# Three per-head channel sums of an RWKV-7 layer: one fp32 product each, or two dense-format passes over a high and a low part

## Chip, cores and metric

One core of one Trainium2 chip. The metric is the device time of one execution in microseconds (us), the median of several executions; lower is better. TensorE multiplies, VectorE and ScalarE do the elementwise work and can read TensorE's results in PSUM, GpSimd does elementwise work in SBUF, SyncE issues most transfers.

## What is computed

One decoder layer over 512 tokens and 2048 channels: an RMS norm, one wide input projection, two token mixers side by side (sliding-window attention and RWKV-7 time mixing, 16 heads of 64 channels each), a gated merge, an output projection, and a SwiGLU FFN with a final norm. The change lies in the RWKV-7 mixer. Three of its steps sum over the 64 channels of a head, for every token:

```python
kk = (k * k_k).astype(f32).reshape(B, T, H, N)
kk = kk / jnp.maximum(jnp.sqrt(jnp.sum(kk * kk, axis=-1, keepdims=True)), 1e-12)    # sum 1
...
var = jnp.mean(jnp.square(y - mean), axis=-1, keepdims=True)                        # sum 3
y = ((y - mean) * lax.rsqrt(var + LNX_EPS)).reshape(B, T, C)
...
bonus = jnp.sum(r4 * k_mod.reshape(B, T, H, N) * r_k.astype(f32), axis=-1, keepdims=True)  # sum 2
```

## The kernel before, in words

Channels lie on the 128 partitions and the 512 tokens along the row, so a "tile" is 128 channels by 512 tokens. A dense tile of a projection is 16 steps (`KD`) of three TensorE matmuls each (`steps`, L1274 to L1276): high part of the weights by high part of the activations, high by low, low by high. High parts are made by ScalarE (`split`, L535 and L543: a copy of the fp32 data into the type `float32r`, which TensorE takes in one pass), low parts of weights by GpSimd (`low_part`, L497), each as fp32 minus high part. SyncE loads the weights of a tile two tiles ahead. The order on each engine is written out by hand, and semaphores join the engines.

The RWKV-7 stage runs once per pair of heads, 8 pairs (p = 0 to 7), each with 7 dense tiles: three "front" tiles (k, r, v of the pair, `front_tile`), and four gate tiles whose 64 steps are dealt out as filling (`fill(place)`, counts in `FILL`) between the small dependent products of the pair, so that TensorE has dense work while ScalarE and VectorE prepare the next small operand. At each `fill` VectorE and ScalarE also take over a finished gate tile (VectorE evacuates it, L1006 and L877; ScalarE applies the sigmoid and stores it, L662 to L666), at the place where its last step stands.

The three sums are products with a 128x128 block matrix of ones (`head_ones`, or `head_mean` = 1/64), 128x512 fp32 each:

- Sum 1 (L1414). VectorE squares `kkbuf` into `tmp1` (L1018, `ksq_ready`). TensorE runs it between front tiles 1 and 2. VectorE reads it at L1044, ScalarE takes the root (L686).
- Sum 2 (L1418). VectorE makes `tmp2` = r x r_k x k at L1047. TensorE runs the product after front tile 2 and `fill("prep")`, when `prep_ready` (L1056) has come; the transposes of `icl`, `kap` and `vbuf` follow (L1423), those of `vbuf` when VectorE has made `vbuf` by the shift at L1058 (L894, L896). VectorE reads the sum at L1062.
- Sum 3 (L1568), the last of the pair. `head_center` by `csum` (L1565, fp32) gives y - mean in bank R[0]; ScalarE copies it (L740) and squares it into `tmp1` (L741, `cen_read`), while TensorE does the two steps of `fill("center")`, the last of the pair's 64. After sum 3 TensorE goes on to front tile 0 of the next pair. VectorE's order here is: evacuate the last gate tile (in `fill("center")`, it waits for TensorE's last step of it), then wait for sum 3 and read it at L1151; then ScalarE's root (L744) and the end of the pair (L1153 to L1161). ScalarE's order: L741, then the split of a weight tile (which waits for the same gate tile), the sigmoid, then the root.

Of the kernel before, what the change touches and what calls it, by code (L numbers as in the profile page):

```python
# [29 lines left out]
P = 128  # L30
D_MODEL, T_SEQ = 2048, 512
KD = D_MODEL // P
# [5 lines left out]
PAIRS = WIDTH // P  # L38
# [35 lines left out]
C_MUK, C_MUR, C_MUV, C_DB, C_IB, C_KK, C_KA, C_RK, C_LW, C_LB = range(10)  # L74
# [50 lines left out]
def build_layer(nc, xT, w_slots, w_ups, w_gu, w_down, norms, pair_cst, low_mu,  # L125
                sinks, consts, scan_lq, level_masks, att_cst, out):
    f32, f32r, u8 = mybir.dt.float32, mybir.dt.float32r, mybir.dt.uint8
    ALU, ACT = mybir.AluOpType, mybir.ActivationFunctionType
    AX = mybir.AxisListType.X
    MUL, ADD, SUB = ALU.mult, ALU.add, ALU.subtract  # L130
    V, A, PE = nc.vector, nc.scalar, nc.tensor
# [8 lines left out]
    ident, ones, head_ones, head_mean, head_center = (cst[:, i, :] for i in range(5))  # L140
# [41 lines left out]
    rw = Arena(nc, front.at)  # L182
# [6 lines left out]
    cp = [rw(f"cp{i}", [NCST]) for i in range(2)]  # L189
    middle, carry = rw("middle", [NB]), rw("carry", [NB])  # L190
    kbuf, rbuf, vbuf = (rw(n, [T_SEQ]) for n in ("kbuf", "rbuf", "vbuf"))
    grow, csum, a_in, icl = (rw(n, [T_SEQ]) for n in ("grow", "csum", "a_in", "icl"))
    kkbuf, kap, tmp2, gbuf, bonus = (
        rw(n, [T_SEQ]) for n in ("kkbuf", "kap", "tmp2", "gbuf", "bonus"))
    scratch_end = rw.at
    zq = rw("zq", [NB, 2, P])
    lq = rw("lq", [2, NB, 3, P])
    Lt = rw("Lt", [2, NB, P])
    Ln = rw("Ln", [2, NB, CHUNK])
    Y = rw("Y", [2, NB, P])  # L200
# [8 lines left out]
    gout = [rw(f"gout{i}", [T_SEQ]) for i in range(2)]  # L209
    upper, same_block = rw("upper", [P]), rw("same_block", [P])  # L210
    block_of, place_in = rw("block_of", [P // BASE]), rw("place_in", [BASE])
    column, partial, inverse = (
        a_in[:, i * UNITS * BASE:(i + 1) * UNITS * BASE].rearrange("p (w n) -> p w n", w=UNITS)
        for i in range(3))
# [26 lines left out]
    with ExitStack() as ctx:  # L241
        def sem(name):
            return ctx.enter_context(nc.semaphore(name))

        dense = [ctx.enter_context(nc.psum_tensor(f"dense{i}", [P, T_SEQ], f32)) for i in range(2)]
        R = [ctx.enter_context(nc.psum_tensor(f"work{i}", [P, T_SEQ], f32)) for i in range(6)]
# [9 lines left out]
        evacuated = sem("evacuated")  # L256
        cst_loaded, att_loaded, rw_loaded = sem("cst_loaded"), sem("att_loaded"), sem("rw_loaded")
        norms_loaded = sem("norms_loaded")
        x_loaded = [sem(f"x_loaded{g}") for g in range(KD // 2)]
        sq_ready, ss_done = sem("sq_ready"), sem("ss_done")  # L260
        sq_used = sem("sq_used")
        ms_ready, rms_ready = sem("ms_ready"), sem("rms_ready")
# [12 lines left out]
        ksq_ready, kn_done, kn_read, kn_root = (  # L275
            sem("ksq_ready"), sem("kn_done"), sem("kn_read"), sem("kn_root"))
        prep_ready, bonus_done, bonus_read = sem("prep_ready"), sem("bonus_done"), sem("bonus_read")
# [9 lines left out]
        join_w_done, join_x_done, join_done = sem("join_w_done"), sem("join_x_done"), sem("join_done")  # L287
        join_w_read, join_x_read, join_read = sem("join_w_read"), sem("join_x_read"), sem("join_read")
        g_seen, join_seen = sem("g_seen"), sem("join_seen")
        spread_ready, spread_done, base_ready = (  # L290
            sem("spread_ready"), sem("spread_done"), sem("base_ready"))
        m1_done, rhs_ready, m2_done, u_ready = (
# [3 lines left out]
        cen_done, cen_read = sem("cen_done"), sem("cen_read")  # L296
        var_done, var_read, var_root = sem("var_done"), sem("var_read"), sem("var_root")
        y_fin, y_stored = sem("y_fin"), sem("y_stored")
        gate_ready, gate_stored = sem("gate_ready"), [sem(f"gate_stored{s}") for s in range(2)]

        ystage_loaded = [sem(f"ystage_loaded{h}") for h in range(PAIRS)]
        yb_hi, attn_lo, rwkv_lo = sem("yb_hi"), sem("attn_lo"), sem("rwkv_lo")
        gin_loaded = [sem(f"gin_loaded{s}") for s in range(2)]
        attn_half, merge_read = sem("attn_half"), sem("merge_read")
# [26 lines left out]
        def by_block(ap):  # L331
            return ap.rearrange("p (t n) -> p t n", t=NB)
# [41 lines left out]
        def _(sp):  # L374
# [9 lines left out]
            half = SLOT // 2  # L384
            for g in range(KD // 2):
                sp.dma_start(X[:, 2 * g:2 * g + 2, :],
                             xT[2 * g:2 * g + 2].rearrange("k p t -> p k t")).then_inc(x_loaded[g], 16)
                if g < 2:
                    sp.dma_start(raw[g][:, 0:half], w_slots[g][:, 0:half]).then_inc(first_raw[g], 16)
                if g in (3, 5):  # L390
                    s = (g - 3) // 2
                    sp.dma_start(raw[s][:, half:SLOT], w_slots[s][:, half:SLOT]).then_inc(raw_loaded[s], 16)
# [27 lines left out]
            for h in range(PAIRS):  # L420
                end = min(2 * h + 2, KD - 1)
                sp.dma_start(ystage[:, 2 * h:end, :], y_dram[2 * h:end].rearrange("k p t -> p k t")
                             ).then_inc(ystage_loaded[h], 16)
            for s in range(2):
                sp.wait_ge(gate_stored[s], 16 * (2 * PAIRS + 1))
            for m in range(2):
# [98 lines left out]
        def _(act):  # L525
# [8 lines left out]
            def copy(dst, src, scale=1.0):  # L534
                return A.activation(dst, src, ACT.Copy, scale=scale)  # L535
# [11 lines left out]
            copy(tmp1[:, 0:1], proj[:, 0:1])  # L547
            act.wait_ge(norms_loaded, 16)
            def hi_part(k):
                act.wait_ge(x_loaded[k // 2], 16)  # L550
                copy(H_hi[:, k, :], X[:, k, :], norm_g[:, 0, k:k + 1]).then_inc(h_hi_ready, 1)

            def square(k):
# [92 lines left out]
            for i in range(PAIRS // 2):  # L646
                for u in range(2):
                    p = i * 2 + u
                    c = cp[u]

                    def front_tile(j):

                        split(index(i, 2 * RW_TILES, RW0 + u * RW_TILES + j + 2))

                    def gate_step(tile, k):

                        if k < KD - 1:
# [17 lines left out]
                    A.activation(icl[:], R[1][:], ACT.Sigmoid, bias=c[:, C_IB:C_IB + 1]  # L675
                                 ).then_inc(up_read, 1)
                    copy(gbuf[:], R[2][:]).then_inc(up_read, 1)

                    act.wait_ge(cum_ready, p + 1)
                    A.activation(a_in[:], csum[:], ACT.Exp, scale=-LAMBDA)  # L680
# [3 lines left out]
                    front_tile(1)  # L684
                    act.wait_ge(kn_read, p + 1)
                    A.activation(tmp1[:], tmp1[:], ACT.Sqrt).then_inc(kn_root, 1)  # L686
                    front_tile(2)
                    fill("prep")
                    for bank, dst, count in ((R[1], btok, 1), (R[2], ktok, 2), (R[0], vtk, 3)):
# [48 lines left out]
                    fill("y")  # L738
                    act.wait_ge(cen_done, p + 1)
                    copy(kkbuf[:], R[0][:])  # L740
                    A.activation(tmp1[:], R[0][:], ACT.Square).then_inc(cen_read, 1)  # L741
                    fill("center")
                    act.wait_ge(var_read, p + 2)
# [2 lines left out]

            act.wait_ge(tile_done, MERGE0)
            for k in range(KD - 1):
                act.wait_ge(ystage_loaded[k // 2], 16)
                copy(H_hi[:, k, :], ystage[:, k, :]).then_inc(yb_hi, 1)  # L750
            act.wait_ge(y_fin, PAIRS)
            copy(H_hi[:, KD - 1, :], bonus[:]).then_inc(yb_hi, 1)
# [64 lines left out]
        def _(dve):  # L817
# [4 lines left out]
            def fence():  # L822

                V.drain()  # L824
# [153 lines left out]
            for level in range(BASE_LEVELS):  # L978
# [10 lines left out]
            V.tensor_copy(same_block[:].rearrange("p (b i) -> p b i", i=BASE),  # L989
                          block_of[:].unsqueeze(2).to_broadcast([P, P // BASE, BASE]))  # L990
            fence()
            for i in range(PAIRS // 2):
                for u in range(2):
                    p = i * 2 + u
                    n0 = i * (2 * RW_TILES) + RW0 + u * RW_TILES
                    c = cp[u]
                    col = lambda k: c[:, k:k + 1]
                    s0 = (RW0 + u * RW_TILES) % 2

                    def gate_step(tile, k):  # L1000

                        if k < KD - 1:
# [27 lines left out]
                                    by_block(csum[:])[:, 0:NB - 1, P - 1:P],  # L1030
                                    middle[:, 1:NB].unsqueeze(2), ADD)
                    V.tensor_tensor(zn, by_block(csum[:]), by_block(grow[:]), SUB).then_inc(cum_ready, 1)

                    V.tensor_scalar(tmp2[:], icl[:], 1.0, col(C_KA), SUB, MUL)
                    fence()
# [8 lines left out]
                    V.tensor_scalar(tmp1[:], R[3][:], 1e-24, None, ALU.max).then_inc(kn_read, 1)  # L1044
                    fence()
                    V.tensor_tensor(q, by_block(rbuf[:]), by_block(a_in[:]), MUL)
                    V.scalar_tensor_tensor(tmp2[:], rbuf[:], col(C_RK), kbuf[:], MUL, MUL)  # L1047
                    dve.wait_ge(kn_root, p + 1)
                    V.reciprocal(tmp1[:], tmp1[:])
                    fence()  # L1050
# [3 lines left out]
                    V.scalar_tensor_tensor(tmp1[:], icl[:], -1.0, kkbuf[:], MUL, MUL)  # L1054
                    fence()
                    V.tensor_tensor(icl[:], tmp1[:], grow[:], MUL).then_inc(prep_ready, 1)  # L1056
                    evacuate(proj[:, 1:T_SEQ + 1], n0 + 2, s0)
                    shift(vbuf[:], col(C_MUV))  # L1058
                    fence()
# [87 lines left out]
                    for place in ("u", "state", "y", "center"):  # L1147
                        fill(place)

                    dve.wait_ge(var_done, p + 1)  # L1150
                    V.tensor_scalar(tmp2[:], R[1][:], LNX_EPS, None, ADD).then_inc(var_read, 1)  # L1151
                    dve.wait_ge(var_root, p + 1)
# [113 lines left out]
        def _(pe):  # L1266
# [114 lines left out]
            for i in range(PAIRS // 2):  # L1381
                for u in range(2):
                    p = i * 2 + u
# [26 lines left out]
                    PE.matmul(R[2][:], up[0:rest, 2, :], low[2][0:rest, :], start=False, stop=True  # L1410
                              ).then_inc(ups_done, 1)
                    front_tile(tile_ix(1))
                    pe.wait_ge(ksq_ready, p + 1)
                    PE.matmul(R[3][:], head_ones, tmp1[:], start=True, stop=True).then_inc(kn_done, 1)  # L1414
                    front_tile(tile_ix(2))
                    fill("prep")
                    pe.wait_ge(prep_ready, p + 1)
                    PE.matmul(R[3][:], head_ones, tmp2[:], start=True, stop=True).then_inc(bonus_done, 1)  # L1418
                    for bank, src in ((R[1], icl), (R[2], kap), (R[0], vbuf)):
                        if src is vbuf:  # L1420
                            pe.wait_ge(shifted, p * 3 + N_LOW + 3)
# [7 lines left out]
                    for t in range(NB):  # L1429
# [5 lines left out]
                        for src, half in ((icl, 0), (kap, 2 * P)):  # L1435
                            for e in range(2):
# [3 lines left out]
                                                 start=True, stop=True)  # L1440
# [23 lines left out]
                    for at_level, level in enumerate(range(BASE_LEVELS, LEVELS)):  # L1464
                        if at_level:
                            pe.wait_ge(p2_read, p * (2 * SOLVE_LEVELS) + 2 * at_level)
                        for t in range(NB):
                            for e in range(2):
                                done = PE.matmul(RW[heads[e], t * HALF:(t + 1) * HALF], Ln[:, e, t, :],
                                                 second_halves(Y[:, e, t, :], level),  # L1470
                                                 start=True, stop=True)
                        done.then_inc(w1_done, 1)
                        for e in range(2):
                            for t in range(NB):
                                at = (e * NB + t) * CHUNK
# [9 lines left out]
                        for t in range(NB):  # L1485
                            for e in range(2):
                                for c in range(2):
# [4 lines left out]
                                                     start=True, stop=True)  # L1492
# [7 lines left out]
                    for t in range(NB):  # L1500
                        at = slice(t * CHUNK, (t + 1) * CHUNK)
# [4 lines left out]
                    for e in range(2):  # L1506
                        for t in range(NB):
                            at = slice((e * NB + t) * CHUNK, (e * NB + t + 1) * CHUNK)
# [56 lines left out]
                    PE.matmul(R[0][:], head_center, csum[:], start=True, stop=True).then_inc(cen_done, 1)  # L1565
                    fill("center")
                    pe.wait_ge(cen_read, p + 2)
                    PE.matmul(R[1][:], head_mean, tmp1[:], start=True, stop=True).then_inc(var_done, 1)  # L1568


            pe.wait_ge(evacuated, MERGE0 + 2)
# [178 lines left out]
```

## Time and profile before

| | |
|---|---|
| median of 3 runs | 2953.98 us (2952.21 to 2959.7) |
| the profiled execution | 2954.66 us, span 2952.9 us |
| TensorE busy | 2883.0 us, 98% of the span |
| VectorE, ScalarE, GpSimd busy | 932.0, 927.3, 1264.8 us |
| granted TensorE clock, mean | 0.993 |
| the RWKV-7 stage | about 240 to 1131 us of the span, 112 us a pair |

Times in a timeline row count from the start of the span. "PE" is TensorE's matmul row, "PEld" its weight load, "DVE" VectorE, "ACT" ScalarE, "POOL" GpSimd, "SP" SyncE. An "x2" behind an fp32 product says that it is issued as two instructions. Matmuls are pipelined and overlap in the rows, so the time that one takes from the stream is the distance from start to start, not its length. In brackets stands how long the engine was idle before the row, and what ended that.

### The profile page before, as it was taken

The numbers are of one execution on the slowest core, as the hardware profiler recorded it, in microseconds if no ns is written. First come the engines' busy times: TensorE is split into PE (matmuls) and PEld (weight loads), VectorE is DVE, ScalarE is ACT, GpSimd is POOL, SyncE is SP. The second block draws the span as 40 slices with busy tenths as digits, with TensorE's granted clock in tenths as the row PEclk, the third lists the DMA queues.
The fourth block names the chain that finished last, engine by engine and source line by source line (L and its number), as shares of the span: only waits on it lengthen the run. The fifth ranks groups of instructions, "written<-read, shape, count | busy, mean of one in ns | idle before, by whom it ended". The sixth has DMA issues, their size and how long they took to land.

```text
span 2952.9 us, 37923 instructions
## 1 busy us (share of the span) xinstructions
PE 2883.0 (98%) x14744; PEld 2321.6 (79%) x14744; DVE 932.0 (32%) x1435; ACT 927.3 (31%) x1180; POOL 1264.8 (43%) x1020
## 2 busy tenths in 40 slices
PE   8999999999999998999999999999999999999997
PEld 7766777777777776888888888888888888888885
DVE  5666345345355354223321110111101111011123
ACT  5443333333333333222233321333123331222221
POOL 2323333323333234455544544454444444445453
PEclk9999999999999999999999999999999999999998
DMA  5222212222222214334343222322233222322222
GB/s 178 72 72 98 93 68 83 86 74 83 78 70 94 74 69 154 142 139 153 144 146 119 89 93 95 111 87 97 88 105 102 91 93 88 115 94 91 91 97 97
DMA packets 63511, 296.08 MB, mean 100 GB/s; under 512 B 6720, under 2 KB 8000, under 8 KB 39232
## 3 DMA queue, kind: packets, MB, share of 16 engines
q1 hardware_dynamic: 55456, 280.17, 27.3%
q10 hardware_dynamic: 7968, 14.68, 1.3%
q8 instruction: 62, 1.02, 0.1%
q14 instruction: 25, 0.20, 0.0%
HBM read 274.12 MB, written 20.71 MB: 100 GB/s over the span
## 4 chain that ended last, share of the span: by engine, by line
PE 91%; DVE 4%; ACT 2%; issue 1%; POOL 1%; DVEq 1%; DMA 0%; ACTq 0%; SPq 0%; POOLq 0%
PE dense L1274 27%; PE dense L1276 27%; PE dense L1275 26%; PE work L1437 1%; PE work L1275 1%; PE work L1276 1%; PE work L1274 1%; DVEq L824 1%; ACT whi L535 1%; PE work L1489 1%; DVE a_in L1080 1%; PE work L1534 0%; POOL H_lo L510 0%; DVE probs L926 0%; PE work L1459 0%
## 5 line engine op out<-in xcount | busy, mean ns | idle before, releaser
L497 POOL TENSOR_TENSOR wlo<-raw,whi 128x512 fp32r<-128x512 f32 (+1 forms) x1008 | 1252.1, 1272 | 1655.7 <-ACT whi L535 1655.7
L1274 PE MATMUL dense<-H_hi,whi 128*128 128x512 f32 x2672 | 1081.3, 405 | 19.1 <-DVE H_lo L852 9.4
L1276 PE MATMUL dense<-H_hi,wlo 128*128 128x512 f32 x2672 | 1044.4, 391 | 0.0
L1275 PE MATMUL dense<-H_lo,whi 128*128 128x512 f32 x2672 | 1043.9, 391 | 0.0
L535 ACT ACTIVATE whi<-raw 128x2048 fp32r<-128x2048 f32 (+2 forms) x261 | 455.6, 1747 | 1540.6 <-PE dense L1276 1455.4
L1274 PEld LDWEIGHTS dense<-H_hi,whi 128*128 128x128 f32 x2672 | 503.6, 188 | 151.6 <-issue 40.6
L1276 PEld LDWEIGHTS dense<-H_hi,wlo 128*128 128x128 f32 x2672 | 503.0, 188 | 108.2
L1275 PEld LDWEIGHTS dense<-H_lo,whi 128*128 128x128 f32 x2672 | 503.9, 189 | 104.2 <-issue 8.5
L1276 PE MATMUL dense<-G_hi,wlo 128*128 128x512 f32 x704 | 273.9, 389 | 0.0
L1275 PE MATMUL dense<-G_lo,whi 128*128 128x512 f32 x704 | 273.9, 389 | 0.0
L1274 PE MATMUL dense<-G_hi,whi 128*128 128x512 f32 x704 | 273.9, 389 | 0.0
L1217 DVE TENSOR_TENSOR hid<-rstd,dense 128x512 f32<-128x512 f32 x44 | 30.3, 688 | 442.9 <-PE dense L1276 442.9
L1229 DVE TENSOR_TENSOR resid<-resid,dense 128x512 f32 (+1 forms) x64 | 44.0, 688 | 391.0 <-PE dense L1276 391.0
L1276 PEld LDWEIGHTS dense<-G_hi,wlo 128*128 128x128 f32 x704 | 132.1, 188 | 27.6
L1275 PEld LDWEIGHTS dense<-G_lo,whi 128*128 128x128 f32 x704 | 132.1, 188 | 27.6
L1274 PEld LDWEIGHTS dense<-G_hi,whi 128*128 128x128 f32 x704 | 132.1, 188 | 27.1
L1214 DVE TENSOR_TENSOR gate_n<-rstd,dense 128x512 f32<-128x512 f32 x44 | 30.3, 688 | 312.9 <-PE dense L1276 312.0
L1276 PE MATMUL dense<-M_hi,wlo 128*128 128x512 f32 x256 | 99.6, 389 | 0.0
L1274 PE MATMUL dense<-M_hi,whi 128*128 128x512 f32 x256 | 99.6, 389 | 0.0
L1275 PE MATMUL dense<-M_lo,whi 128*128 128x512 f32 x256 | 99.6, 389 | 0.0
L1222 DVE TENSOR_TENSOR G_lo<-hid,G_hi 128x512 f32 x44 | 54.8, 1246 | 42.8 <-ACT G_hi L535 42.8
L535 ACT ACTIVATE Lt<-work 128x128 f32<-128x128 f32 (+2 forms) x136 | 41.3, 328 | 73.8 <-PE work L1437 43.9
(249 smaller groups left out, 2227.9 us busy)
## 6 DMA issues: line engine op xcount, KB each, us to landing
raw<-w_slots SPq DMA_DIRECT2D x101, 1024.0 KB, 4.9
raw<-w_gu SPq DMA_DIRECT2D x88, 1024.0 KB, 4.8
raw<-w_down SPq DMA_DIRECT2D x64, 704.0 KB, 4.0
gates_dram<-gout ACTq DMA_DIRECT2D x32, 256.0 KB, 2.0
gin<-gates_dram SPq DMA_DIRECT2D x16, 512.0 KB, 3.8
X<-xT SPq DMA_DIRECT2D x8, 512.0 KB, 9.6
xin<-xT SPq DMA_DIRECT2D x16, 256.0 KB, 3.4
x_dram<-x ACTq DMA_DIRECT2D x16, 256.0 KB, 3.6
```

The lines of the kernel that those rows point to most:

```text
L497: done = nc.gpsimd.tensor_tensor(wlo[s][:, at], raw[s][:, at], whi[s][:, at].bitcast(f32), SUB)
L535: return A.activation(dst, src, ACT.Copy, scale=scale)
L824: V.drain()
L1080: V.tensor_reduce(column, units.rearrange("p w (b i) -> p w i b", i=BASE), AX, ADD)
L1214: V.tensor_tensor(gate_n[:], rstd[:], dense[s][:], MUL).then_inc(bank_read, 1)
L1217: V.tensor_tensor(hid[:], rstd[:], dense[1 - s][:], MUL).then_inc(bank_read, 1)
L1222: V.tensor_tensor(tile_of(G_lo, t), hid[:], tile_of(G_hi, t).bitcast(f32), SUB).then_inc(g_lo_ready, 1)
L1229: V.tensor_tensor(tile_of(resid, m), tile_of(resid, m), dense[s][:], ADD).then_inc(bank_read, 1)
L1274: PE.matmul(bank[:], whi[s][:, wk], hi[:, k, :], start=(k == first), stop=False)
L1275: PE.matmul(bank[:], whi[s][:, wk], lo[:, k, :], start=False, stop=False)
L1276: done = PE.matmul(bank[:], wlo[s][:, wk], hi[:, k, :], start=False, stop=(k == last))
L1437: done = PE.matmul(g_bank(2 * t + e)[:, half:half + 2 * P], src[heads[e], tok], zq[heads[e], t].rearrange("p a n -> p (a n)"), start=True, ...
```

## The change

Each of the three operands is divided into a high part (ScalarE, `float32r`) and a low part (VectorE, operand minus high part, `float32r`), and the sum is taken in two dense-format passes into the same bank. The block matrices are copied once into `float32r` tiles by VectorE. For sum 3 ScalarE squares the bank a second time, straight into the high part. The buffers overlay ones that are free at that point: `sum_hi`, `sum_lo` lie on the solve's buffers, `var_hi` on `icl`, `var_lo` on `kap`. Some semaphores of loads are shared to stay within their number (`x_loaded` and `ystage_loaded` become `rows_loaded`); the waits stay equivalent.

```diff
 # ScalarE, in the pair
                     copy(gbuf[:], R[2][:]).then_inc(up_read, 1)
+                    act.wait_ge(ksq_ready, p + 1)
+                    copy(sum_hi, tmp1[:]).then_inc(sum_hi_ready, 1)
...
                     A.activation(tmp1[:], tmp1[:], ACT.Sqrt).then_inc(kn_root, 1)
+                    act.wait_ge(rk_ready, p + 1)
+                    act.wait_ge(kn_done, p + 1)
+                    copy(sum_hi, tmp2[:]).then_inc(sum_hi_ready, 1)
                     front_tile(2)
...
                     copy(kkbuf[:], R[0][:])
+                    A.activation(var_hi, R[0][:], ACT.Square).then_inc(sum_hi_ready, 1)
                     A.activation(tmp1[:], R[0][:], ACT.Square).then_inc(cen_read, 1)
 # VectorE, once before the pairs
+            V.tensor_copy(sum_of[:], head_ones)
+            V.tensor_copy(mean_of[:], head_mean).then_inc(heads_ready, 1)
 # VectorE, in the pair
                     V.tensor_tensor(zn, by_block(csum[:]), by_block(grow[:]), SUB).then_inc(cum_ready, 1)
+                    dve.wait_ge(sum_hi_ready, p * 3 + 1)
+                    V.tensor_tensor(sum_lo, tmp1[:], sum_hi.bitcast(f32), SUB).then_inc(sum_lo_ready, 1)
...
-                    V.scalar_tensor_tensor(tmp2[:], rbuf[:], col(C_RK), kbuf[:], MUL, MUL)
+                    V.scalar_tensor_tensor(tmp2[:], rbuf[:], col(C_RK), kbuf[:], MUL, MUL).then_inc(rk_ready, 1)
...
                     V.tensor_tensor(icl[:], tmp1[:], grow[:], MUL).then_inc(prep_ready, 1)
+                    dve.wait_ge(sum_hi_ready, p * 3 + 2)
+                    V.tensor_tensor(sum_lo, tmp2[:], sum_hi.bitcast(f32), SUB).then_inc(sum_lo_ready, 1)
                     evacuate(proj[:, 1:T_SEQ + 1], n0 + 2, s0)
...
                     for place in ("u", "state", "y", "center"):
                         fill(place)
 
+                    dve.wait_ge(cen_read, p + 2)
+                    dve.wait_ge(sum_hi_ready, p * 3 + 3)
+                    V.tensor_tensor(var_lo, tmp1[:], var_hi.bitcast(f32), SUB).then_inc(sum_lo_ready, 1)
                     dve.wait_ge(var_done, p + 1)
 # TensorE, in the pair
-                    pe.wait_ge(ksq_ready, p + 1)
-                    PE.matmul(R[3][:], head_ones, tmp1[:], start=True, stop=True).then_inc(kn_done, 1)
+                    pe.wait_ge(heads_ready, 1)
+                    pe.wait_ge(sum_lo_ready, p * 3 + 1)
+                    PE.matmul(R[3][:], sum_of[:], sum_hi, start=True, stop=False)
+                    PE.matmul(R[3][:], sum_of[:], sum_lo, start=False, stop=True).then_inc(kn_done, 1)
...
                     pe.wait_ge(prep_ready, p + 1)
-                    PE.matmul(R[3][:], head_ones, tmp2[:], start=True, stop=True).then_inc(bonus_done, 1)
+                    pe.wait_ge(sum_lo_ready, p * 3 + 2)
+                    PE.matmul(R[3][:], sum_of[:], sum_hi, start=True, stop=False)
+                    PE.matmul(R[3][:], sum_of[:], sum_lo, start=False, stop=True).then_inc(bonus_done, 1)
...
                     pe.wait_ge(cen_read, p + 2)
-                    PE.matmul(R[1][:], head_mean, tmp1[:], start=True, stop=True).then_inc(var_done, 1)
+                    pe.wait_ge(sum_lo_ready, p * 3 + 3)
+                    PE.matmul(R[1][:], mean_of[:], var_hi, start=True, stop=False)
+                    PE.matmul(R[1][:], mean_of[:], var_lo, start=False, stop=True).then_inc(var_done, 1)
```

## Rows read from the trace of the kernel before

**Rows 1.** The chain that ended last, share of the span by engine (page, part 4)

```profile
PE 91%; DVE 4%; ACT 2%; issue 1%; POOL 1%; DVEq 1%; DMA 0%; ACTq 0%; SPq 0%; POOLq 0%
```

**Rows 2.** Timeline of TensorE about sum 1 of pair 2: start, length, engine, line

```profile
480.95 1.02 PE L1414 MATMUL work<-tmp,cst 128*128 128x512 f32 x2
...
482.04 0.39 PE L1275 MATMUL dense<-H_lo,whi 128*128 128x512 f32 x1
482.27 0.40 PE L1276 MATMUL dense<-H_hi,wlo 128*128 128x512 f32 x1
```

**Rows 3.** Timeline of TensorE about sum 2 of pair 2

```profile
495.43 1.02 PE L1418 MATMUL work<-tmp,cst 128*128 128x512 f32 x2
...
497.17 0.60 PE L1423 MATMUL work<-cst,vbuf 128*128 128x128 f32 x4
```

**Rows 4.** Timeline of VectorE in pair 2, about the two first sums

```profile
481.15 0.69 DVE L877 TENSOR_TENSOR proj<-rstd,dense 128x512 f32<-128x512 f32 x1 [1.50 <-PE dense L1276]
...
492.33 0.69 DVE L1056 TENSOR_TENSOR icl<-tmp,grow 128x512 f32<-128x512 f32 x1
492.94 0.68 DVE L877 TENSOR_TENSOR proj<-rstd,dense 128x512 f32<-128x512 f32 x1
...
494.49 0.75 DVE L896 SCALAR_TENSOR_TENSOR vbuf<-tmp,cp,proj 128x512 f32<-128x512 f32 x1
```

**Rows 5.** Timeline of ScalarE in pair 2

```profile
477.24 0.63 ACT L680 ACTIVATE a_in<-csum 128x512 f32<-128x512 f32 x1 [2.83 <-DVE zq L1032]
...
492.96 1.92 ACT L535 ACTIVATE whi<-raw 128x2048 fp32r<-128x2048 f32 x1 [7.89 <-PE dense L1276]
```

**Rows 6.** Timeline of GpSimd in pair 2

```profile
494.96 5.14 POOL L497 TENSOR_TENSOR wlo<-raw,whi 128x512 fp32r<-128x512 f32 x4 [5.71 <-ACT whi L535]
```

**Rows 7.** VectorE's earlier low parts, one line of source: min, median, max ns

```profile
L839 DVE TENSOR_TENSOR wlo<-raw,whi x8: 686/688/694, 7.9 to 23.2; 128x512 fp32r<-128x512 f32 x8
```

**Rows 8.** Timeline of all engines about sum 3 of pair 2

```profile
566.13 0.59 ACT L741 ACTIVATE tmp<-work 128x512 f32<-128x512 f32 x1
...
566.83 1.07 PE L1568 MATMUL work<-tmp,cst 128*128 128x512 f32 x2
567.09 1.92 ACT L535 ACTIVATE whi<-raw 128x2048 fp32r<-128x2048 f32 x1 [0.37 <-PE dense L1276]
567.10 0.69 DVE L877 TENSOR_TENSOR gout<-rstd,dense 128x512 f32<-128x512 f32 x1 [11.04 <-PE dense L1276]
...
567.97 0.39 PE L1275 MATMUL dense<-H_lo,whi 128*128 128x512 f32 x1
...
569.09 3.80 POOL L497 TENSOR_TENSOR wlo<-raw,whi 128x512 fp32r<-128x512 f32 x3 [10.31 <-ACT whi L535]
```

**Rows 9.** Who waited for whom: engine, line, releaser: us in total, times, longest

```profile
PE work L1459 <- DVE rbuf L1084: 12.2, 8, 1.5
...
PE dense L1274 <- POOL H_lo L510: 7.5, 1, 7.5
```

**Rows 10.** Timelines of pair 0: VectorE before it, then all engines about sum 2

```profile
239.75 0.22 DVE L977 COPY upper<-Y 128x128 f32<-128x128 f32 x1
...
269.83 1.59 DVE L896 SCALAR_TENSOR_TENSOR vbuf<-tmp,cp,proj 128x512 f32<-128x512 f32 x1
...
271.48 0.66 PE L1423 MATMUL work<-cst,vbuf 128*128 128x128 f32 x4 [1.35 <-DVE vbuf L896]
```

**Rows 11.** Timeline of TensorE in the attention stage: a pause between dense steps

```profile
217.26 1.07 PE L1346 MATMUL work<-cst,probs 128*128 128x128 f32 x8 [1.65 <-issue]
```

**Rows 12.** Windows of TensorE: stretch, its length, busy (x), granted clock, DMA share, GB/s

```profile
216.00:218.00 2.00, 0.74 (x7) 1.00 0.00 0
285.50:287.00 1.50, 1.34 (x3) 0.50 0.00 0
```

**Rows 13.** The centring product L1565: ns, first and last start; pairs 1 to 2, 2 to 3

```profile
L1565 PE MATMUL work<-csum,cst x4: 590/592/594, 452.6 to 565.0; 128*128 128x512 f32 x4
...
L1565 PE MATMUL work<-csum,cst x4: 590/592/594, 564.6 to 678.5; 128*128 128x512 f32 x4
```

More of the change, by code:

```diff
@@ L191, in build_layer @@
     kbuf, rbuf, vbuf = (rw(n, [T_SEQ]) for n in ("kbuf", "rbuf", "vbuf"))
-    grow, csum, a_in, icl = (rw(n, [T_SEQ]) for n in ("grow", "csum", "a_in", "icl"))
-    kkbuf, kap, tmp2, gbuf, bonus = (
-        rw(n, [T_SEQ]) for n in ("kkbuf", "kap", "tmp2", "gbuf", "bonus"))
+    grow, csum, a_in = (rw(n, [T_SEQ]) for n in ("grow", "csum", "a_in"))
+    icl_at = rw.at
+    icl, kkbuf = rw("icl", [T_SEQ]), rw("kkbuf", [T_SEQ])
+    kap_at = rw.at
+    kap, tmp2, gbuf, bonus = (rw(n, [T_SEQ]) for n in ("kap", "tmp2", "gbuf", "bonus"))
     scratch_end = rw.at
@@ L197, in build_layer @@
     lq = rw("lq", [2, NB, 3, P])
+    solve_at = rw.at
     Lt = rw("Lt", [2, NB, P])
@@ L211, in build_layer @@
     block_of, place_in = rw("block_of", [P // BASE]), rw("place_in", [BASE])
+    sum_of, mean_of = (rw(n, [P], f32r) for n in ("sum_of", "mean_of"))
+    sum_at = Arena(nc, solve_at)
+    sum_hi, sum_lo = (sum_at(n, [T_SEQ], f32r)[:] for n in ("sum_hi", "sum_lo"))
+    var_hi, var_lo = (Arena(nc, at)(n, [T_SEQ], f32r)[:] for n, at in (("var_hi", icl_at), ("var_lo", kap_at)))
     column, partial, inverse = (
@@ L258, in build_layer @@
         norms_loaded = sem("norms_loaded")
-        x_loaded = [sem(f"x_loaded{g}") for g in range(KD // 2)]
+        rows_loaded = [sem(f"rows_loaded{g}") for g in range(KD // 2)]
         sq_ready, ss_done = sem("sq_ready"), sem("ss_done")
@@ L289, in build_layer @@
         g_seen, join_seen = sem("g_seen"), sem("join_seen")
+        rk_ready, sum_hi_ready, sum_lo_ready, heads_ready = (
+            sem("rk_ready"), sem("sum_hi_ready"), sem("sum_lo_ready"), sem("heads_ready"))
         spread_ready, spread_done, base_ready = (
@@ L299, in build_layer @@
         gate_ready, gate_stored = sem("gate_ready"), [sem(f"gate_stored{s}") for s in range(2)]
-        ystage_loaded = [sem(f"ystage_loaded{h}") for h in range(PAIRS)]
         yb_hi, attn_lo, rwkv_lo = sem("yb_hi"), sem("attn_lo"), sem("rwkv_lo")
@@ L386, in _ @@
                 sp.dma_start(X[:, 2 * g:2 * g + 2, :],
-                             xT[2 * g:2 * g + 2].rearrange("k p t -> p k t")).then_inc(x_loaded[g], 16)
+                             xT[2 * g:2 * g + 2].rearrange("k p t -> p k t")).then_inc(rows_loaded[g], 16)
                 if g < 2:
@@ L422, in _ @@
                 sp.dma_start(ystage[:, 2 * h:end, :], y_dram[2 * h:end].rearrange("k p t -> p k t")
-                             ).then_inc(ystage_loaded[h], 16)
+                             ).then_inc(rows_loaded[h], 16)
             for s in range(2):
@@ L549, in hi_part @@
             def hi_part(k):
-                act.wait_ge(x_loaded[k // 2], 16)
+                act.wait_ge(rows_loaded[k // 2], 16)
                 copy(H_hi[:, k, :], X[:, k, :], norm_g[:, 0, k:k + 1]).then_inc(h_hi_ready, 1)
@@ L748, in _ @@
             for k in range(KD - 1):
-                act.wait_ge(ystage_loaded[k // 2], 16)
+                act.wait_ge(rows_loaded[k // 2], 32)
                 copy(H_hi[:, k, :], ystage[:, k, :]).then_inc(yb_hi, 1)
```

## The prediction

> **What bounds the kernel now.** I read the chain of waits first. It lies on TensorE for 91% of the span and on VectorE for 4% [rows 1], so a microsecond taken from TensorE's stream counts nearly in full, and one added to VectorE or ScalarE counts only where TensorE waits for it. The list of who waited for whom then shows where that is: in the RWKV-7 stage TensorE waits once a pair for VectorE at L1459, 12.2 us in all, and at the stage's end 7.5 us for GpSimd [rows 9]. The timelines of a steady pair (pair 2; pairs 1 to 6 repeat it) give the slack at each sum. Ahead of sum 3 TensorE hardly waits at all.
>
> **The price of a sum in TensorE's stream.** Sum 1 starts at 480.95 and the second dense matmul behind it at 482.04, 1.09 later; a dense matmul takes 0.23 from start to start (482.04 to 482.27) [rows 2]. So the fp32 product takes 1.09 - 0.23 = 0.86 us, and two dense-format passes 0.46. Each sum saves 0.40 where nothing waits; 24 sums would save 9.6 us, which is the most that the change can give.
>
> **Added for sum 1.** ScalarE's copy (about 0.6) falls into its 2.83 of idle ahead of L680 [rows 5]. VectorE's low part is of the kind of L839, 0.69 [rows 7], and VectorE idles 1.50 ahead of the evacuation at 481.15 [rows 4], where it waits for a tile of TensorE. Both hidden. If that cover were gone, up to 0.69 would be handed down VectorE's chain to `vbuf`. TensorE keeps the 0.40.
>
> **Added for sum 2.** ScalarE's second copy stands behind the root L686, in 7.89 of idle ahead of the split at 492.96 [rows 5]; that split isn't held up. The low part stands on VectorE between L1056 and the evacuation L877, which start 0.61 apart [rows 4], so everything behind moves by 0.61: `vbuf` would start at 495.10 instead of 494.49. TensorE is free for the transposes of `vbuf` at 497.17 now [rows 3] and 0.80 earlier after both savings, at 496.37. Alone that would fit (495.10 + 0.75). But GpSimd starts its weight low parts at 494.96 [rows 6], and at 494.56 when TensorE's tile ends 0.40 sooner; the same instruction `vbuf` took 1.59 in pair 0, while GpSimd was at work, against 0.75 here [rows 10, 4]. So I take 495.10 + 1.59 = 496.69, with the hand-over 496.75, and TensorE gains 497.17 - 496.75 = 0.42 on both sums together. The bounds are 0.80 (no stretching) and a loss of 0.5 (the low part is stretched to 1.59 too). Over pairs 1 to 7: -0.42 x 7 = -2.9 us, bounds -5.6 and +3.5.
> The Trainium skill (GPSIMD Engine Reference, table of specifications) says that GpSimd's SBUF interface is shared with VectorE instructions that have two SBUF inputs. By that rule the two stretched kinds are the low parts and `vbuf`, not the evacuation, whose second input is in PSUM; with the rule the term is -2.9, without it -5.6. The trace agrees for `vbuf` [rows 10].
>
> **Added for sum 3, the term that decides.** TensorE's `fill("center")` holds the last step of a gate tile, and VectorE's evacuation of that tile waits for it and stands ahead of the new low part. It starts at 567.10, 0.27 after sum 3 has started today at 566.83 [rows 8]. The low part follows 0.61 later (the spacing above) and takes 0.69: it ends at 568.40, while GpSimd is idle until 569.09 [rows 8], so nothing stretches it. ScalarE's squares (0.59 each, the new one ahead) are done by 567.3 and are not the last to come. TensorE starts the passes at about 568.45, 1.62 late, behind which stands the whole next pair. It needs 0.46 + 0.23 to the second dense matmul's start, and 0.05 for the restart (1.14 here against 1.09 at sum 1 [rows 8, 2]): 569.19 instead of 567.97, so +1.22 a pair, the 0.40 saved already in it. Bounds +1.1 (the passes start as soon as the write ends) and +2.1 (a low part of 1.59). Pairs 0 to 6: +8.5 us. In pair 7 the sum lies ahead of the 7.5 us wait for GpSimd [rows 9], whose chain starts with the split of ScalarE at the gate tile's end; the added square holds it by at most 0.1. What comes after sum 3 on VectorE and ScalarE waits for the root, which stands behind ScalarE's split and sigmoid anyway; front tile 0 of the next pair covers it.
>
> **Pair 0.** TensorE waits 1.35 for `vbuf` there [rows 10], so VectorE's additions count: two block copies of 0.22 each (the copy L977 has that size [rows 10]), and the second low part, made while GpSimd is busy, 1.59. Together +2.0; bounds +0.9 and +3.5.
>
> **Cost nothing:** the shared semaphores (the same transfers and waits) and the overlaid buffers (free there). No DMA moves.
>
> **Sum:** -2.9 + 8.5 + 0.1 + 2.0 = +7.7 us. On the profiled execution that is 2954.66 + 7.7 = 2962.4; the median of the runs lies 0.7 lower, so I predict 2961.7, 0.26% above before. Measurement of this kernel can tell about 0.3%, 8.9 us, from no change: the forecast is "a little slower, within 0.3%".
>
> **Rivals.**
> - *Slower: the low part of sum 2 meets GpSimd in every pair.* It is ready to run at 492.94 and GpSimd starts at 494.56. If the split and the weight low parts came more than 0.9 us sooner than I think, it would take 1.59, `vbuf` would end 0.9 later, and TensorE would wait for it: +0.9 x 7 = +6.3, time 2968. For it: how often such instructions are stretched. Against: the order of rows 4 and 6. Decides from the point where GpSimd starts before 493.6. Chance 0.20, smaller forms of it included, since 1.2 us more than my sum already passes 0.3%.
> - *Slower: the new pause lowers TensorE's clock.* After the pause at L1459 the granted clock was 0.50 (1.2 GHz) in pair 0 [rows 12], and in two other pairs; from pair 2 to 3, one of these, the centring products lie 1.5 us further apart than from pair 1 to 2 (113.9 against 112.4) [rows 13]. If the new pause of 1.5 us did this in each of 7 pairs, it would cost 10.5 us more, 2972; twice, +3. Against it: the pause of 1.65 between dense steps of the attention stage left the clock at 1.00 [rows 11, 12], and another of 1.70 did too; at L1459 small products surround the pause. Chance 0.10. The Trainium skill (TensorE: Matmul & The Clock Gate, section A second HAM failure mode) tells of a kernel whose short idles between groups of matmuls made the clock swing; by it this rival would be the rule. The attention rows speak against it here.
> - *Slower: the passes don't run as dense ones*, say as fp32 products each. The saving of 0.40 would be lost, +0.4 x 7 at sum 3 and +2.9 in front: +5.7, 2967.4. The dense stream uses the same type at 0.23. Chance 0.05.
> - *Faster by over 0.3%:* all 9.6 us are kept, 2944.4. It would need VectorE to make the low part before the gate tile's evacuation, and its order forbids that. Clock falls (three now, 1.5 each) may become fewer as pairs shift, which brings at most 4.5. Chance 0.04.
>
> **The numbers.** My forecast and all else within 0.3% of before has 0.61. The sure core is the pause of sum 3 less what sums 1 and 2 give back. Low end: -5.6 + 1.1 x 7 + 0.1 + 0.9 = +3.1, with one or two falls of the clock fewer (-2.3) +0.8, or 2955. High end: front term 0, sum 3 +8.5, pair 0 +3.5, one fall more: +13.5, 2967.5. Faster 0.04, same 0.61, slower 0.35 (0.20 + 0.10 + 0.05).
>
> **What would show it.** Right: a pause of TensorE of about 1.5 us ahead of sum 3's passes in pairs 0 to 6, released by VectorE's `var_lo`; none at sum 1; at most 0.5 ahead of the transposes of `vbuf`; 0.46 from the start of a sum to the next matmul's; pairs about 0.8 us longer, but for clock falls. Wrong: no pause at sum 3 (then faster), `sum_lo` rows of 1.6 in steady pairs, a clock of 0.50 behind sum 3, or passes further apart than 0.23.

## The result, and the profile after

The changed kernel takes 2964.33 us (median of 10 runs, 2959.69 to 2966.68) against 2956.0 before (10 runs, 2952.21 to 2959.7): ratio 1.0026, 95% interval 1.0016 to 1.0035. That is 7.7 us by the ratio (4.7 to 10.3 by its interval) and 8.3 between the medians, where 7.7 was forecast: a little slower, within 0.3%. The profiled execution has a span of 2962.7 us (2952.9 before), mean granted clock 0.993 as before.

The chain that ended last, by engine (the page's part 4). It answers to [rows 1]: TensorE has given 4 points, three of which VectorE and its queue (`DVEq`) took.

```profile
PE 87%; DVE 6%; DVEq 2%; ACT 2%; issue 1%; POOL 1%; DMA 0%; ACTq 0%; SPq 0%; POOLq 0%
```

Who waited for whom, TensorE's rows of the changed kernel (total us, times, longest), which answer to [rows 9]. L1596 is sum 3, L1486 the spread product (L1459 before), L1444 sum 2, L1438 sum 1, L1450 the transposes.

```profile
PE work L1596 <- DVE var_lo L1172: 12.3, 8, 1.5
PE work L1486 <- DVE rbuf L1104: 12.2, 8, 1.5
...
PE dense L1297 <- POOL H_lo L518: 6.1, 1, 6.1
...
PE work L1444 <- DVE sum_lo L1076: 3.0, 1, 3.0
...
PE work L1438 <- DVE sum_lo L1050: 2.0, 1, 2.0
PE work L1450 <- DVE vbuf L910: 1.7, 8, 0.4
```

The first row is new: a wait of 1.54 us ahead of sum 3, once in each pair. In pair 7 it only shortens the wait for GpSimd behind it, 7.5 to 6.1. The waits of L1444 and L1438 happen once, in pair 0; in the kernel before, TensorE waited 1.59 at sum 2 of pair 0 (L1418) and not at all at sum 1.

Timeline of all engines about sum 3 of pair 2, which answers to [rows 8]:

```profile
573.73 0.60 ACT L755 ACTIVATE tmp<-work 128x512 f32<-128x512 f32 x1
574.21 1.92 ACT L543 ACTIVATE whi<-raw 128x2048 fp32r<-128x2048 f32 x1
574.22 0.69 DVE L891 TENSOR_TENSOR gout<-rstd,dense 128x512 f32<-128x512 f32 x1 [11.05 <-PE dense L1299]
574.83 0.68 DVE L1172 TENSOR_TENSOR var_lo<-tmp,var_hi 128x512 fp32r<-128x512 f32 x1
575.66 0.48 PE L1596 MATMUL work<-var_hi,mean_of 128*128 128x512 f32 x1 [1.54 <-DVE var_lo L1172]
575.97 0.39 PE L1597 MATMUL work<-var_lo,mean_of 128*128 128x512 f32 x1
576.20 0.40 PE L1297 MATMUL dense<-H_hi,whi 128*128 128x512 f32 x1
576.21 5.04 POOL L505 TENSOR_TENSOR wlo<-raw,whi 128x512 fp32r<-128x512 f32 x4 [10.31 <-ACT whi L543]
576.44 0.39 PE L1298 MATMUL dense<-H_lo,whi 128*128 128x512 f32 x1
```

ScalarE's square is done at 574.33, but VectorE evacuates the gate tile first and makes the low part from 574.83 to 575.51. From the centring product to the second dense matmul behind sum 3 it is 576.44 - 571.69 = 4.75 us, against 567.97 - 564.57 = 3.40 before: sum 3 costs 1.35 us a pair, its 0.40 of saving counted.

VectorE, GpSimd and TensorE about sum 2 of pair 2 (three timelines), which answer to [rows 3, 4, 6]:

```profile
500.40 0.69 DVE L1076 TENSOR_TENSOR sum_lo<-tmp,sum_hi 128x512 fp32r<-128x512 f32 x1
...
502.56 1.61 DVE L910 SCALAR_TENSOR_TENSOR vbuf<-tmp,cp,proj 128x512 f32<-128x512 f32 x1
```

```profile
502.06 4.50 POOL L505 TENSOR_TENSOR wlo<-raw,whi 128x512 fp32r<-128x512 f32 x3 [5.34 <-ACT whi L543]
```

```profile
502.53 0.39 PE L1444 MATMUL work<-sum_hi,sum_of 128*128 128x512 f32 x1
...
504.22 0.66 PE L1450 MATMUL work<-cst,vbuf 128*128 128x128 f32 x4 [0.20 <-DVE vbuf L910]
```

The low part takes 0.69 and is in time. `vbuf`, moved behind it, now runs beside GpSimd, takes 1.61 instead of 0.75, and TensorE waits for it. From sum 2 to the transposes of `vbuf` it is 1.69 us, against 1.74 before: sum 2 gives back 0.05 of its 0.40. From there to the spread product a pair then takes 14.18 us, against 14.10 before, so even the 0.05 is gone again.

### The profile page after: what moved, and what is told of

The parts are those of the page before. It is cut to its first block, busy times and chain, and to the rows that moved or that the text cites. A ratio compares the mean times of both kernels' runs of the same rounds, so it can differ in the third digit from the quotient of the medians.

```text
span 2962.7 us, 38013 instructions
## 1 busy us (share of the span) xinstructions
PE 2879.3 (97%) x14744; PEld 2324.2 (78%) x14744; DVE 953.4 (32%) x1461; ACT 940.9 (32%) x1204; POOL 1267.8 (43%) x1020
## 4 chain that ended last, share of the span: by engine, by line
PE 87%; DVE 6%; DVEq 2%; ACT 2%; issue 1%; POOL 1%; DMA 0%; ACTq 0%; SPq 0%; POOLq 0%
PE dense L1297 26%; PE dense L1299 26%; PE dense L1298 25%; DVEq L838 2%; PE work L1464 1%; PE work L1298 1%; PE work L1299 1%; PE work L1297 1%; ACT whi L543 1%; PE work L1516 1%; DVE a_in L1100 1%; DVE vbuf L910 0%; PE work L1561 0%; PE work L1398 0%; POOL H_lo L518 0%
```

## The experiments

Each run is read in two ways: by its time, and in its trace by the distance between the centring products (L1565 before) of neighbouring pairs. That distance comes in two values in most traces, one of them 1.3 to 2.0 us longer. The longer one goes with a fall of TensorE's granted clock to 0.50 at the spread product of that pair. "Pair" is the shorter value, "falls" counts the longer ones among the seven distances of pairs 0 to 7 in the one trace of each kernel, "pair 0" is the start of its centring product in the span. Times of kernels that ran in different rounds are compared by their ratios to the kernel before, which ran in each round.

| kernel | pair, us | falls | pair 0, us | median, us | ratio to before (95%) |
|---|---|---|---|---|---|
| before | 112.0 | 2 | 340.5 | 2954 to 2956 | |
| changed | 113.0 | 1 | 345.4 | 2964.33 | 1.0026 (1.0016 to 1.0035) |
| e1 sum 3 fp32 | 111.6 | 5 | 342.2 | 2957.46 | 1.0008 (0.9999 to 1.0017) |
| e7 only sum 3 | 113.3 | 2 | 344.5 | 2967.29 | 1.0045 (1.003 to 1.006) |
| e2 sum 2 fp32 | 112.9 | 1 | 342.8 | 2960.9 | 1.0022 (1.0012 to 1.0031) |
| e3 low part first | 112.5 | 0 | 340.0 | 2955.86 | 1.0007 (0.9998 to 1.0017) |
| e4 blocks by ScalarE | 113.0 | 2 | 342.6 | 2964.62 | 1.0032 (1.002 to 1.0044) |
| e5 before, filling moved | 112.05 | 3 | 339.6 | 2954.04 | 0.9999 (0.999 to 1.0008) |
| e6 low first, filling moved, blocks by ScalarE | 111.5 to 111.7 | 5 | 341.5 | 2957.41 | 1.0006 (0.9997 to 1.0015) |
| e8 as e6, sum 2 fp32 | 111.3 | 5 | 339.6 | 2954.77 | 1.0 (0.9991 to 1.0009) |
| e10 before, filling at solve | 109.2 | 0 | 335.4 | 2928.45 | 0.9908 (0.9891 to 0.9924) |
| e9 as e10, sums 1 and 3 | 108.4 | 0 | 336.8 | 2925.43 | 0.9897 (0.9881 to 0.9914) |
| e11 as e10, all three sums | 108.4 | 0 | 338.1 | 2927.29 | 0.9904 (0.9888 to 0.9921) |

(In e9 and e11 two distances of 109.7 are not falls of the clock, and neither is the last one in e10, 110.5: there TensorE waits 1.2 us for VectorE's `Y`. In e4 one of 113.7 is none either: there the wait ahead of sum 3 was 1.90.)

**Which of the three sums costs: e1, e7, e2.** e1 takes sum 3 back:

```diff
-                    A.activation(var_hi, R[0][:], ACT.Square).then_inc(sum_hi_ready, 1)
...
-                    V.tensor_tensor(var_lo, tmp1[:], var_hi.bitcast(f32), SUB).then_inc(sum_lo_ready, 1)
...
-                    PE.matmul(R[1][:], mean_of[:], var_hi, start=True, stop=False)
-                    PE.matmul(R[1][:], mean_of[:], var_lo, start=False, stop=True).then_inc(var_done, 1)
+                    PE.matmul(R[1][:], head_mean, tmp1[:], start=True, stop=True).then_inc(var_done, 1)
```

> Sum 3 goes back to one fp32 product; sums 1 and 2 stay in two passes. Theory P (the pause ahead of sum 3, behind VectorE's low part and its evacuation, is the loss): no pause at sum 3; the steady pair takes 112.0 - 0.37 = 111.6 us against 112.0 before and 113.0 changed; over 6 pairs -2.2 us, less the loss of about 4.5 us in pair 0, so some +2 us on before, 1.0005 to 1.001. Rival Q (the low parts of sums 1 and 2 on VectorE are the loss, through vbuf): the pair stays near 112.8 and the time near 1.0025.

The pair took 111.62, the time 1.0008: as P has it, and not as Q. e7 takes sums 1 and 2 back in the same manner and keeps sum 3:

> Only sum 3 in two passes; sums 1 and 2 as fp32 products. Theory P: the pause stays 1.5 us and the steady pair takes 112.0 + 1.35 = 113.35 us; the time is about +9.5 us for seven pairs and +2.5 for the block copies ahead of pair 0 (they stay in), some 1.004. Rival Q: the pair falls back towards 112.0 and the time to before's.

The pair took 113.3 and the time 1.0045, with the same wait of 1.54 us ahead of sum 3. So sum 3 alone costs 1.3 a pair, and sums 1 and 2 together give 0.3 to 0.4 back (113.3 against 113.0 here, 112.0 against 111.6 in e1). e2 takes back sum 2 alone:

> Sum 2 goes back to one fp32 product; sums 1 and 3 stay in two passes. Theory V (sum 2 gives nothing back, because its low part delays vbuf and GpSimd then stretches it): the steady pair stays at 113.0 us, the wait of TensorE for vbuf in the steady pairs is gone; pair 0 becomes about 1.7 us shorter (no low part under GpSimd's work); time 1 to 2 us below the changed kernel. Rival W (each sum gives its 0.40 back): the pair becomes 113.4 us.

The pair took 112.9, no longer than with sum 2 in two passes, and the wait for `vbuf` in steady pairs is gone. VectorE's row of `vbuf` in this run (timeline of pair 2) is back at its old length:

```profile
499.12 0.76 DVE L907 SCALAR_TENSOR_TENSOR vbuf<-tmp,cp,proj 128x512 f32<-128x512 f32 x1
```

V holds: sum 2 in two passes is worth nothing in a steady pair. The ratio fell from 1.0026 to 1.0022, which is 1.2 us, inside the 1 to 2 expected; the intervals overlap, so by time alone it isn't shown.

**VectorE's order at sum 3: e3.**

```diff
-                    for place in ("u", "state", "y", "center"):
+                    for place in ("u", "state", "y"):
                         fill(place)
                     dve.wait_ge(cen_read, p + 2)
                     dve.wait_ge(sum_hi_ready, p * 3 + 3)
                     V.tensor_tensor(var_lo, tmp1[:], var_hi.bitcast(f32), SUB).then_inc(sum_lo_ready, 1)
+                    fill("center")
```

> In the changed kernel VectorE makes the low part of sum 3 ahead of the last gate tile's evacuation, as soon as ScalarE's second square is there. Theory P with VectorE's order as the cause: the low part starts about 0.4 us sooner and the pause falls from 1.5 to about 1.1 us; the steady pair takes 112.5 to 112.6 us, the time is 3 us below the changed kernel. Rival S (ScalarE's two squares set the pause, not VectorE's order): the pause stays 1.5 and the pair 113.0.

ScalarE, VectorE and TensorE of this run about sum 3 of pair 2 (one timeline):

```profile
567.24 0.60 ACT L755 ACTIVATE tmp<-work 128x512 f32<-128x512 f32 x1
...
567.88 0.69 DVE L1172 TENSOR_TENSOR var_lo<-tmp,var_hi 128x512 fp32r<-128x512 f32 x1 [11.19 <-ACT tmp L755]
568.48 0.68 DVE L891 TENSOR_TENSOR gout<-rstd,dense 128x512 f32<-128x512 f32 x1
568.71 0.47 PE L1597 MATMUL work<-var_hi,mean_of 128*128 128x512 f32 x1 [1.08 <-DVE var_lo L1172]
```

The pause fell from 1.54 to 1.08 and the pair to 112.5: VectorE's queue, with the evacuation ahead of the low part, was 0.5 of the 1.35; the rest is ScalarE's second square and the subtraction themselves. The ratio fell from 1.0026 to 1.0007, 5.6 us where 3 were expected. 0.5 x 7 pairs are 3.5. In the trace, which is the fastest of this kernel's ten runs, the clock also fell in no steady pair, and the centring product of pair 0 came 5.4 us sooner. This last can't be an effect of the edit, which acts only behind that product: it is the same code in another execution.

**Pair 0: e4.** It moves the two block copies to ScalarE, behind its wait for the same loads.

> The changed kernel with the two block copies made by ScalarE, in its idle time ahead of pair 0, instead of by VectorE. Theory B (pair 0 lost 4.6 us and not 2.0 because these two copies took 1.17 and 1.33 us on VectorE, beside GpSimd, and all of it stands on the chain to vbuf): TensorE reaches the centring product of pair 0 2 to 2.5 us sooner, and the time is 2 us below the changed kernel. Rival: the low parts alone hold pair 0 up, and the copies are hidden: no difference. Steady pair 113.0 in both.

The changed kernel's VectorE had these two copies, beside GpSimd, and later the low part of sum 2 (timeline of pair 0):

```profile
243.28 1.17 DVE L1006 CAST sum_of<-cst 128x128 fp32r<-128x128 f32 x1
244.37 1.33 DVE L1007 CAST mean_of<-cst 128x128 fp32r<-128x128 f32 x1
...
268.14 1.79 DVE L1074 TENSOR_TENSOR icl<-tmp,grow 128x512 f32<-128x512 f32 x1
269.86 1.75 DVE L1076 TENSOR_TENSOR sum_lo<-tmp,sum_hi 128x512 fp32r<-128x512 f32 x1
```

Without them, sum 2 of pair 0 came at 271.52 instead of 271.75: 0.2 gained. VectorE reached the first shift 4.3 us sooner, and then lost it again, since GpSimd's low parts, 2.0 us later here because the weights came later, stretched other rows (the scan took 2.31, against 1.22 in the changed kernel). The centring product did come 2.9 us sooner, but 2.6 of that lie in two stretches in which the changed kernel's clock had been at 0.50 for a time: from the transposes to the spread product (14.18 us against 15.48) and from there to the centring product (53.59 against 54.92). The time didn't fall. Theory B is not borne out, and because GpSimd moved too, the run doesn't decide how much the copies cost. e7, which has the copies and not the two low parts in front, started sum 2 of pair 0 at 270.91, against 268.12 before: either addition alone made it nearly as late as both.

What pair 0 has beside this is a fall of the clock. Windows of the changed kernel (stretch, length, busy of PE, PEld, DVE, ACT, POOL, granted clock, DMA share, GB/s), ahead of and behind sum 2 of pair 0, then about sum 3 of pair 2:

```profile
270.00:271.50 1.50, 0.00 (x0) 0.00 (x0) 1.50 (x1) 0.00 (x0) 1.50 (x2) 0.86 0.00 0
271.50:273.00 1.50, 1.25 (x4) 0.98 (x5) 1.41 (x3) 0.00 (x0) 1.50 (x2) 0.50 0.00 0
574.50:576.00 1.50, 0.34 (x2) 0.32 (x3) 1.01 (x2) 1.50 (x1) 0.00 (x0) 1.00 0.00 0
576.00:577.50 1.50, 1.50 (x8) 1.23 (x7) 0.69 (x1) 1.10 (x3) 1.29 (x2) 1.00 0.00 0
```

The wait of 3.0 us for the low part of sum 2 ends at half clock (1.2 GHz). The waits of 1.54 at sum 3 are not followed by it in pairs 0 to 6 of this trace.

**Cover for sum 3: e5, e6, e8.** e5 is the control, the kernel before with filling steps moved; e6 is the changed kernel with that filling, e3's order and e4's copies; e8 is e6 with sum 2 as an fp32 product.

```diff
-FILL = {..., "rhs": 2, "u": 3, "state": 2, "y": 2, "center": 2}
+FILL = {..., "rhs": 2, "u": 2, "state": 2, "y": 2, "center": 6}
```

> The kernel before with four of the pair's filling steps moved: one step less at each u (3 to 2), four more at center (2 to 6). Control for the next run. If the moved filling is free: steady pair 112.0 us and the time within 0.1% of before. If two steps don't cover ScalarE's copy of utok: TensorE waits at it four times a pair.

> The changed kernel with the low part of sum 3 ahead of the last evacuation, six filling steps at center instead of two, and the block copies on ScalarE. Theory P: the high and low parts of sum 3 are covered by 4.1 us of dense steps, no pause is left, and sum 3 gives its 0.40 back as well: steady pair 111.2 to 111.3 us; with some 2 us lost in pair 0 about -4 us on before, 0.9985, give or take 3 us for falls of TensorE's clock. Rival (the passes have a cost of their own, whatever the cover): the pair stays above 111.6.

> As the run before, but with sum 2 as one fp32 product. If sum 2 gives nothing back in steady pairs even here: steady pair the same 111.2 to 111.3 us, pair 0 about 1.7 us shorter, time 1 to 2 us lower than with all three: 0.998. If it gives its 0.40 back: pair 111.6, time 1 us higher.

The control is neutral (112.05, 0.9999). In e6 TensorE goes into and out of sum 3 without a pause (timeline of pair 2):

```profile
570.74 0.40 PE L1300 MATMUL dense<-H_hi,wlo 128*128 128x512 f32 x1
570.97 0.39 PE L1597 MATMUL work<-var_hi,mean_of 128*128 128x512 f32 x1
571.20 0.39 PE L1598 MATMUL work<-var_lo,mean_of 128*128 128x512 f32 x1
571.43 0.40 PE L1298 MATMUL dense<-H_hi,whi 128*128 128x512 f32 x1
```

The rows are 0.23 apart: two passes take what two dense matmuls take, and the rival cost of the passes themselves is out. The pair is 0.4 to 0.55 shorter than the control's with all three sums (e6 has two distances without a fall, 111.50 and 111.67; 0.8 was expected) and 0.7 shorter with sums 1 and 3; sum 2 costs 0.15 to 0.3 here. But neither run beats before. Sums 1 and 3 gain 0.7 in each of seven pairs, 5 us, and the clock falls five times instead of two or three. The clock of all runs goes the same way: its mean is 0.991 in e6 and 0.992 in e8 (11 runs each), and 0.993 before (29 runs). The expectations of 0.9985 for e6 and 0.998 for e8 missed by this.

**The pause at the spread product: e10, e9, e11.** All the falls in steady pairs, in every trace above, lay behind the pause of 1.5 us at the spread product (L1459, [rows 9]). These runs fill it.

```diff
-FILL = {"prep": 4, "tok": 3, "gram": 2, "solve": 2, ..., "u": 3, ..., "center": 2}
+FILL = {"prep": 4, "tok": 2, "gram": 2, "solve": 5, ..., "u": 2, ..., "center": 4}
```

> The kernel before with filling steps moved: tok 3 to 2, each u 3 to 2, solve 2 to 5, center 2 to 4. The three more steps at solve (2.1 us) should cover the wait of 0.5 us ahead of the transposes of Lt and most of the pause of 1.5 us at the spread product. Theory K (the falls of TensorE's clock in steady pairs all come from that pause): no fall in pairs 1 to 7, steady pair 112.0 - 1.9 = 110.1 us, time -15 us less the 4 falls now: 0.993. Rival: the falls come from elsewhere or the cover is missing at tok or u: falls stay, pair above 111.

Three steps more now stand ahead of the pause (`solve`), one of them from `tok`. The rest, and the two more at `center`, come from `u`; e5 showed that steps can be moved from `u` to `center` at no cost.

Windows of pairs 1 to 6, the kernel before and then e10:

```profile
450.00:1050.00 600.00, 587.06 (x3800) 452.11 (x3798) 297.24 (x487) 222.77 (x345) 204.83 (x151) 0.99 0.23 80
```

```profile
450.00:1050.00 600.00, 598.32 (x3908) 465.44 (x3907) 313.18 (x508) 227.31 (x359) 216.61 (x156) 1.00 0.24 83
```

The clock stays at 1.00, no steady pair has a fall, and the pair is 2.8 us shorter, 109.2 (110.1 was expected). Of the 0.9 beyond that, 0.56 is a wait that the expectation didn't have: before, TensorE waited in each pair for ScalarE's `Lt` at L1489, 5.3 us in all, and here it doesn't. The time is 0.9908 of before: eight pairs of 2.8 are 22.4, and two or three falls of 1.6 the rest of the 27 us. The mean granted clock rose from 0.993 to 0.9955 (4 runs). Theory K holds for the steady pairs; one fall is left in pair 0, behind a wait of 2.9 us at sum 2.

> The same filling, with sums 1 and 3 in two passes, the low part of sum 3 ahead of the last evacuation, sum 2 fp32. If TensorE's stream now counts in full: 0.7 to 0.8 us a pair below the run before (109.4), some 4 us in all after 1 to 2 us lost in pair 0: 0.9915 to 0.992 on before. If something else now bounds the pair: the same time as the run before.

> The same filling with all three sums in two passes and the low part of sum 3 first. Sum 2 cost 0.16 us a pair more than the fp32 product in the earlier pair of runs; the same here would give a pair 0.1 to 0.2 us longer than with two sums, and 1 to 3 us more in all with pair 0. If sum 2 gives its 0.40 back instead: pair 0.4 us shorter.

With sums 1 and 3 in two passes the pair is 0.8 shorter still. 2925.43 us (2924.11 to 2926.62) lies below e10's 2928.45 (2926.72 to 2929.01); the four runs of each don't overlap, if only by 0.1 us. This is the fastest version of the study, and here the dense-format sums are worth 3.0 us, 0.1%. Sum 2 as well (e11) leaves the pair as it is, where 0.1 to 0.2 more was expected. Its median is 1.9 us higher, but its runs (2924.65 to 2928.56) overlap with e9's; in the traces its pair 0 is 1.2 us later.

## Why the prediction was right, step by step

The mechanism is as forecast; that the sum met 7.7 to the tenth is luck. In the two profiled executions the span grew by 9.8 us, 5.3 us of it between the centring products of pairs 0 and 7, and some terms missed by more than the total did.

- **The price of a sum** (0.86 for fp32, 0.46 for two passes): shown. Passes stand 0.23 apart, and sum 1 gives 0.37 a pair (from sum 1 to sum 2 it is 14.11 us, against 14.48).
- **Sum 1 hidden in steady pairs:** right, TensorE doesn't wait there; e2 and e1 agree.
- **Sum 2 lost to `vbuf`:** right in mechanism and size. Forecast -0.42 a pair for sums 1 and 2 together, measured -0.37 and -0.05, of which 0.07 is lost again behind the transposes: -2.5 us in seven pairs, where -2.9 was forecast. e2 shows it. The Trainium skill (GPSIMD Engine Reference, table of specifications) names two kinds of VectorE instruction that collide with GpSimd: those with two SBUF inputs, and those in a 2-port performance mode. For the first kind the trace agrees: `vbuf` went from 0.75 to 1.61, while the evacuation L891, with one input in PSUM, took 0.68 in pair 0 beside GpSimd too. Which mode the block copies ran in no row tells.
- **The pause at sum 3:** right in mechanism, the term a little too small: +1.22 forecast, +1.35 measured. The hand-over from VectorE took 0.15 (575.51 to 575.66), not 0.05, and the restart some hundredths more. e1, e7 and e3 show that it is this pause, and that VectorE's order is 0.5 of it.
- **Pair 0:** mis-sized. The step said "two block copies of 0.22 each ... and the second low part, made while GpSimd is busy, 1.59. Together +2.0"; the centring product of pair 0 came 5.0 us later. The copies stand beside GpSimd as well (its low parts ran from 241.83 to 246.86) and took 1.17 and 1.33, though each has one SBUF input, and the low part took 1.75. By place (starts of pair 0's products):

| | sum 1 | sum 2 | transposes of `vbuf` | spread product | centring product |
|---|---|---|---|---|---|
| before | 251.89 | 268.12 | 271.48 | 285.66 | 340.46 |
| changed | 254.39 | 271.75 | 275.02 | 290.50 | 345.42 |
| e3, the same code up to here | 253.59 | 269.40 | 272.49 | 286.66 | 339.99 |

  So 2.5 of the 5.0 come ahead of sum 1, where TensorE waits 2.0 us for the first low part (a wait that the prediction didn't count, and part of which is scatter: e5 and e10, with the code of before up to there, started sum 1 at 253.30 and 251.05); 1.1 between the two sums; and 1.3 between the transposes and the spread product, at half clock, which I hadn't counted. But in e3 only 1.0 is left of them at the spread product, and nothing at the centring product, since the clock fell between these two in the other kernels and not in e3. There GpSimd's low parts began at 268.93 instead of 268.11, behind VectorE's `icl` and low part instead of beside them, these took 0.69 each instead of 1.79 and 1.75, and the wait of 3.0 us at sum 2 didn't arise. So the 5.0 are one draw, and what pair 0 costs on average is open.
- **Falls of the clock:** the sum took their number as unchanged, with fewer or more of them only in its bounds. In this trace there was one instead of two among the steady distances (-1.8), and this with the shorter wait for GpSimd in pair 7 (-0.4 behind the last centring product) made up most of pair 0's error: -2.5 + 9.5 - 1.8 + 5.0 - 0.4 = 9.8.
- **The rivals.** The low part of sum 2 met GpSimd only in pair 0. The passes ran as dense ones. The pause at sum 3 lowered the clock nowhere, in none of the five traces that have it (changed, e2, e3, e4, e7; 1.1 to 1.9 us). The Trainium skill (TensorE: Matmul & The Clock Gate, A second HAM failure mode) tells of short idles that make the clock swing; the traces agree at another place, the spread product, where a pause of 1.5 us was followed by a granted clock of 0.50 in some pairs. The faster rival would have needed another order on VectorE and cover for it, and e6 and e8 show that even these bring the time only level with before, as long as the pause at the spread product stays.

## What to carry to other kernels

A cheaper matmul form that needs prepared operands pays only where the preparation has cover on every engine it touches, in queue order: here an evacuation that waits for TensorE stood ahead of the new low part, so TensorE's own last step set the start of the work it then waited for. Before saving 0.4 us three times in a loop, look at the largest wait in it: three filling steps put ahead of a pause of 1.5 us, with two more moved to the end of the pair, gave 27 us, nine times what the change gave in its best form. And an instruction that is moved by 0.6 us can move into another engine's busy stretch and double.

## What the runs showed of the hardware

Two pauses of the same length had different consequences. That of 1.54 us at sum 3, with dense matmuls on both sides, was followed by full clock in pairs 0 to 6 of the changed kernel, e2, e4 and e7. (In pair 7 the longer wait for GpSimd comes right behind it.) That of 1.5 us at the spread product, with small products ahead of it, was followed by half clock in some pairs and not in others. How often went with the length of the pair: 5 of 7 distances at 111.3 to 111.7 us, 2 or 3 at 112.0, none at 112.5, one or two at 113.0, two at 113.3, each costing 1.3 to 2.0 us. So a pair 0.4 us shorter can give its gain back. Each single trace is one draw, but the mean granted clock of all runs of a kernel, not only the traced one, orders them alike: 0.991 to 0.992 at 111.3 to 111.7 us (e6, e8, e1), 0.993 to 0.994 at 112.0, 0.995 at 112.5 (e3), 0.993 to 0.994 at 113.0, 0.992 to 0.993 at 113.3 (e7). Why the length matters stays open; e10, e9 and e11 show that without the pause the falls in steady pairs are gone.

The waits ahead of sum 2 of pair 0 show that even a longer pause isn't decisive. With one of 2.9 to 3.0 us the granted clock fell to 0.50, within 1 us of its end, in the changed kernel, e1, e4, e6 and e10; in e11 the same wait of 3.01 us was followed by full clock (1.00 from 268 to 295 us).
